# A hybrid decoder layer: w_in taken in 128 pieces with S5 and attention jobs between them, three homes for the power tables, x split out of PSUM

### What is the reference?

```python
h = rms_norm(x, norm1_w)                       # x: 256 tokens x 2048
z = h @ w_in                                   # w_in: 2048 x 8192, float32
u, q, k, v, g_ssm, g_attn = split(z)           # 1024 each, the gates 2048 each (sigmoid)
y_ssm  = s5_branch(u, ...)                     # 64 groups, 64 complex states, scan over 256 tokens, GELU, GLU
y_attn = diff_attention(q, k, v, positions)    # 8 heads, two softmaxes a head, RoPE, sub-norm
merged = g_ssm * (y_ssm @ w_proj_ssm) + g_attn * (y_attn @ w_proj_attn)
x = x + merged @ w_out
h2 = rms_norm(x, norm2_w)
x = x + hierarchical_moe(h2, ...)              # 32 experts, two for a token, SwiGLU of width 512
out = rms_norm(x, final_norm_w)
```

### Which lines change?

The list of TensorE, ScalarE and VectorE goes by piece and no more by chunk, and a quarter of stage A is four parts after four pieces. The transposes of x are loaded as four halves on two queues, take contiguous columns, and stand between the first pieces; ScalarE and VectorE make the high and low part straight from PSUM. The tables of powers have three places (one in xa, two in s3) where there was one. The small parameter loads go from SyncE's and ScalarE's queues to GpSimd's. GELU's steps stand in the attention rounds, the turning of both branches' outputs in the last pieces. Semaphores that repeated a count are gone, as are TensorE's waits on its own results.

```diff
-        bp = xa[:, 0:2048].rearrange("p (c q i m) -> p c q i m", c=2, q=QP, i=L)
+        bps = [xa[:, 0:2048].rearrange("p (c q i m) -> p c q i m", c=2, q=QP, i=L),
+               s3[:].rearrange("p (t x) -> p t x", t=2)[:, :, 1024:2048].rearrange("p c (q i m) -> p c q i m", q=QP, i=L),
+               s3[:].rearrange("p (t x) -> p t x", t=2)[:, :, 0:1024].rearrange("p c (q i m) -> p c q i m", q=QP, i=L)]
...
-        PE_A = (5, 6, 7, 8)
-        PE_C = (15, 17, 18, 20)
-        PE_QK = 20
-        PE_ROUND = 22
+        U0 = 20
+        A0 = 22
+        C0, CS = 66, 5
+        QK0 = C0 + 3 * CS + 2
+        R0 = QK0 + 4
+        OT0 = R0 + 36
+        YT0 = OT0 + 4
+        BP_HOME, CA_HOME = (0, 1, 2, 0), (2, 1, 0, 1)
...
-        BETWEEN = 1.9
+        BETWEEN = 1.5
...
-        win = blocks_of(a["w_in"][0], KT)
+        win = a["w_in"][0].rearrange("(k p) n -> p k n", k=KT)
...
+            sp.dma_start(ang[0:KT, 0:P], a["norm1_w"][0].rearrange("(k p) -> k p", k=KT)).then_inc(S["w1_in"], 16)
+            for h in range(2):
+                sp.dma_start(x_t[:, 0, h * W:(h + 1) * W], x_d[:, 0, h * W:(h + 1) * W]).then_inc(x_in[h], 16)
...
-                    sp.wait_ge(S["piece_used"], p - RAW + 1)
+                    wait_pieces(sp, p - RAW + 1)
...
-            load_c(act, 1, "ssm_c_im")
+            for h in range(2):
+                act.dma_start(x_t[:, 1, h * W:(h + 1) * W], x_d[:, 1, h * W:(h + 1) * W]).then_inc(x_in[h], 16)
...
+            def high_x(n):
+
+                act.wait_ge(S["v_ready"], n + 1)
+                for k in range(2):
+                    act.activation(ht_r[:, (2 * n + k) * T:(2 * n + k + 1) * T], pb[4 + n % 2][:, k * T:(k + 1) * T], ACT.Copy,
+                                   scale=w1c[:, 2 * n + k:2 * n + k + 1]).then_inc(S["hx_ok"], 1)
...
+            for n in range(7):
+                high_x(n + 1)
+                high_w(n)
...
+            for n, name in enumerate(("ssm_lambda_re", "ssm_lambda_im")):
+                src = a[name][0].rearrange("(g q r h) p -> q g r (h p)", g=4, q=NQ, h=2)
+                for q in range(NQ):
+                    pool.dma_start(p32[q * 8:(q + 1) * 8, n * P:(n + 1) * P], src[q]).then_inc(S["lam_in"], 16)
...
             load_c(pool, 0, "ssm_c_re")
+            load_c(pool, 1, "ssm_c_im")
...
+            def low_x0(n):
+
+                bank = v_bank()
+                v.wait_ge(S["hx_ok"], 2 * n + 2)
+                for k in range(2):
+                    kt = 2 * n + k
+                    ins = v.scalar_tensor_tensor(low_h(n)[0][:, k * T:(k + 1) * T], bank[:, k * T:(k + 1) * T], w1c[:, kt:kt + 1],
+                                                 ht_r[:, kt * T:(kt + 1) * T].bitcast(F32), ALU.mult, ALU.subtract)
+                ins.then_inc(S["v_free"], 1)
...
             for q in range(NQ):
-                if q:
-                    low_w_to(4 * (PE_A[q - 1] + 1) + 2)
-                    if q == 3:
-                        between[0] = 100.0
-                        rotate(0)
-                    between[0] = 4.0
-                    owed[0] = 0.0
-                    v.wait_ge(S["bp_used"], q)
...
+                if q >= 1:
+                    between[0] = 4.5
+                if q == 3:
+                    low_w_to(A0 + 3)
+                    v.wait_ge(S["a_ready"], N_UT + 5)
+                bp = bps[BP_HOME[q]]
...
+            for q in (1, 0):
+                used = 2 - q
+                low_w_to(A0 + 4 * used + 3)
+                v.wait_ge(S["a_ready"], N_UT + A_JOBS * used + 5)
+                c_quarter(q)
+            rotate(0)
...
+            x_turn(0)
+            x_turn(1)
+            for g in range(N_PIECE):
+                if g < 6:
+                    x_turn(g + 2)
+                w_in_piece(g)
+                if g == 7:
                     parameters()
...
+                if U0 <= g < U0 + 2:
+                    u_turn(2 * (g - U0))
+                    u_turn(2 * (g - U0) + 1)
+                if A0 <= g < A0 + 16:
+                    stage_a((g - A0) // 4, (g - A0) % 4)
+                c = g - C0
+                if 0 <= c < 4 * CS and c % CS < 2:
+                    stage_c(c // CS, c % CS)
...
```

More of the change, by code:

```diff
@@ L289, in hybrid_block @@
         w_full = [sem(f"piece{i}_full") for i in range(RAW)]
+        x_in = [sem(f"x_half{i}_in") for i in range(2)]
         block = ctx.enter_context(nc.Block())
-        PE_A = (5, 6, 7, 8)
-        PE_C = (15, 17, 18, 20)
-        PE_QK = 20
-        PE_ROUND = 22
+        U0 = 20
[6 more added lines that the diff above has]
+        BP_HOME, CA_HOME = (0, 1, 2, 0), (2, 1, 0, 1)
         A_JOBS = 7
-        LO_A0 = 2 + 4 + A_JOBS * NQ + NQ + 8 + 2 * 6
-        BETWEEN = 1.9
+        N_UT, N_A = 2 + 4, 2 + 4 + 7 * NQ
+        N_C = N_A + NQ
+        LO_A0 = N_C + 8 + 2 * 6
+        BETWEEN = 1.5
         def load_c(eng, n, name):
@@ L351, in _ @@
                              win[:, c * PK:(c + 1) * PK, b * BLK:(b + 1) * BLK]).then_inc(w_full[p % RAW], 16)
[L352 to L367, removed]
                 if p == RAW + 3:
@@ L513, in out_x, with parameters @@
                 return v.rearrange("p (a b c) -> p a b c", a=out_.shape[1], b=out_.shape[2])
[L515 to L530, removed]
+            def parameters(g):
+                if g == 7:
+                    act.wait_ge(S["pe_params"], 1)
+                    act.activation(dt_, ldt, ACT.Exp).then_inc(S["dt_done"], 1)
+                if g == 8:
+                    act.wait_ge(S["arg_done"], 1)
+                    act.activation(mag, nr, ACT.Exp).then_inc(S["mag_done"], 1)
+                    act.wait_ge(S["lsum_ok"], 1)
+                    act.activation(lamv[:, 2:4], lamv[:, 0:2], ACT.Exp).then_inc(S["lexp_ok"], 1)
+                if g == 9:
+                    act.wait_ge(S["arg_done"], 2)
+                    act.activation(ang[:, 192:288], ang[:, 96:192], ACT.Sin).then_inc(S["sin_done"], 1)
+                    act.activation(ang[:, 288:384], ang[:, 96:192], ACT.Sin, scale=0.5).then_inc(S["sin_done"], 1)
+                if g == 10:
+                    for c in range(2):
+                        a_job(ct[:, c].rearrange("p g q m -> p (g q m)"), BLK)
+                    act.wait_ge(S["a_free"], 2)
+                    act.wait_ge(S["cbd_zero"], 1)
+                if g in (11, 12):
+                    h = g - 11
                     rows = slice(64 * h, 64 * h + 64)
@@ L549, in block_out, with u_out @@
                                    scale=ss[:, 6 + t:7 + t]).then_inc(S["blk_free"], 1)
[L551 to L571, removed]
+            def u_out(n):
+                a_job(ut[:, 4 * n:4 * n + 4].rearrange("p g f j -> p (g f j)"), BLK)
@@ new lines, in stage_a @@
+            def stage_a(q, part):
+                if part < 2:
+                    for h in (2 * part, 2 * part + 1):
+                        a_job(bt[:, 2 * h:2 * h + 2].rearrange("p q c x -> p (q c x)"), BLK)
+                if part == 2:
+                    a_job(wp[:, q * 256:(q + 1) * 256], 256)
+                if part == 3:
+                    for c in range(2):
+                        n = aj[0]
+                        aj[0] += 1
+                        act.wait_ge(S["a_ready"], n + 1)
+                        src = pb[6 + n % 2][:].rearrange("p (q h j) -> p q h j", q=QP, h=2)
+                        for h in range(2):
+                            rows = slice(64 * h, 64 * h + 64)
+                            ins = act.activation(st_j[rows, 1:NJ + 1, c, q * QP:(q + 1) * QP].rearrange("p j q -> p q j"),
+                                                 src[rows, :, h, :], ACT.Copy)
+                        ins.then_inc(S["a_free"], 1)
@@ L573, in stage_c, with states_out @@
+            def states_out(n):
+                if n == 0:
+                    act.wait_ge(S["scan_ok"], 1)
+                    act.wait_ge(S["sbd_zero"], 1)
+                h, c = n // 2, n % 2
+                rows = slice(64 * h, 64 * h + 64)
+                act.activation(sbd[rows, c, h], st_j[rows, 0:NJ, c, :].rearrange("p j q -> p q j"), ACT.Copy,
+                               scale=1.0 - 2.0 * c).then_inc(S["sbd_ok"], 1)
             def stage_c(q):
                 if q == 0:
-                    act.wait_ge(S["scan_ok"], 1)
@@ L577, in stage_c @@
[L577 to L582, removed]
                     act.wait_ge(S["qk_rot"], 1)
@@ L616, in high, with round_turn_out @@
                 act.activation(r45_r[:, hi_slot(hc)], raw_half(hc)[0], ACT.Copy).then_inc(S["hi_ok"], 1)
+            def round_turn_out(r):
+                a_job(aT, BLK)
             def round_out(r):
[L620 to L628, removed]
[L629 to L649 removed]
@@ new lines, in round_out, with o_turn_out, y_turn_out @@
+                nh, t, h0 = (4, 0, 4 * r) if r < 2 else (2, 1, 2 * (r - 2))
+                a_job(oa[:, t, h0 * P:(h0 + nh) * P], nh * P)
+            def o_turn_out(n):
```

(197 more changed lines are left out.)

278 lines of the change are left out of this document (93 added, 185 removed).

### What did one profiled run look like?

How to read it: one execution, slowest core, us unless ns; L and a number is a source line. 1 busy time by engine, 2 the same in 40 slices (tenths; PEclk the granted TensorE clock), 3 DMA queues, 4 the chain that set the end, 5 groups by cost and what they waited for, 6 DMA issues and landing times.

```text
span 1775.6 us, 23467 instructions
## 1 busy us (share of the span) xinstructions
PE 1428.9 (80%) x8518; PEld 814.0 (46%) x8519; DVE 914.1 (51%) x1781; ACT 561.4 (32%) x780; POOL 27.3 (2%) x35
## 2 busy tenths in 40 slices
PE   5999997899989999978776777677677776767775
PEld 4777876777867777752222222222222222222221
DVE  4845586757685655544444444435355453535354
ACT  4533244346644333312221222222222222222222
POOL 1000000000000000000000000000000000000000
PEclk9977798999999998989999898989999989998997
DMA  5742164546446563659999999999969999999995
GB/s 183 185 109 82 60 210 136 169 147 187 155 130 213 162 226 133 237 211 402 417 419 417 419 417 418 417 418 418 417 270 420 416 419 416 420 416 419 417 419 226
DMA packets 144652, 522.59 MB, mean 294 GB/s; under 512 B 21856, under 2 KB 26400, under 8 KB 111200
## 3 DMA queue, kind: packets, MB, share of 16 engines
q1 hardware_dynamic: 142448, 520.40, 76.0%
q0 software_dynamic: 400, 1.32, 0.2%
q10 hardware_dynamic: 1760, 0.28, 0.1%
HBM read 515.41 MB, written 2.10 MB: 291 GB/s over the span
## 4 chain that ended last, share of the span: by engine, by line
PE 46%; DMA 39%; DVE 7%; ACT 4%; issue 3%; SPq 1%; ACTq 1%; DVEq 0%; PEldq 0%
DMA r<-in_expert_w_up 38%; PE pb L1436 17%; PE pb L1590 11%; PE pb L1737 7%; PE pb L1771 2%; PE pb L1482 2%; DVE ring_r L793 1%; PE pb L1704 1%; PE pb L1472 1%; PE pb L1785 1%; SPq L441 1%; PE pb L1575 1%; ACTq L307 1%; PE pb L1786 1%; ACT L708 1%
## 5 line engine op out<-in xcount | busy, mean ns | idle before, releaser
L1436 PE MATMUL pb<-ring_r,ht_r 128*128 128x512 f32 x1024 | 330.7, 405 | 20.2 <-DVE ring_r L793 16.5
L1436 PEld LDWEIGHTS pb<-ring_r,ht_r 128*128 128x128 f32 x1024 | 196.5, 195 | 71.6 <-issue 16.2
L484 ACT ACTIVATE ring_r<-ring 128x1024 fp32r<-128x1024 f32 x128 | 134.7, 1058 | 198.5 <-PE pb L1436 155.0
L793 DVE TENSOR_TENSOR ring_r<-ring,ring_r 128x1024 fp32r<-128x1024 f32 x128 | 154.6, 1222 | 77.1 <-ACT ring_r L484 54.1
L1348 DVE TENSOR_TENSOR xa<-xa,pb 128x512 f32<-128x512 f32 x264 | 169.1, 681 | 10.2 <-PE pb L1786 10.0
L1785 PE MATMUL pb<-z_r,ht_r 128*128 128x512 f32 x264 | 125.9, 477 | 43.6 <-PE pb L1771 22.1
L712 ACT ACTIVATE z_r<-pb 128x512 fp32r<-128x512 f32 x132 | 78.8, 597 | 247.1 <-PE pb L1771 247.1
L1341 DVE TENSOR_TENSOR ypk_r<-pb,z_r 128x512 fp32r<-128x512 f32 x132 | 91.3, 692 | 125.6 <-ACT z_r L712 125.6
L1737 PE MATMUL pb<-r,ht 128*32 128x512 f32 x528 | 86.2, 784 | 75.3 <-DMA r<-in_expert_w_up 75.3
L1737 PE MATMUL pb<-ring,ht 128*32 128x512 f32 x1056 | 126.3, 595 | 9.6 <-DMA ring<-in_expert_w_up 9.6
L1785 PEld LDWEIGHTS pb<-z_r,ht_r 128*128 128x128 f32 x264 | 52.2, 198 | 177.5 <-DVE xa L1348 109.8
(11 more groups left out here) (320 smaller groups left out, 1851.9 us busy)
## 6 DMA issues: line engine op xcount, KB each, us to landing
ring<-in_w_in SPq DMA_DIRECT2D x128, 512.0 KB, 3.8
s<-in_expert_w_gate SPq DMA_DIRECT2D x32, 2048.0 KB, 21.6
ring<-in_expert_w_gate SPq DMA_DIRECT2D x32, 2048.0 KB, 23.4
ring<-in_expert_w_up SPq DMA_DIRECT2D x32, 2048.0 KB, 25.6
r<-in_expert_w_up SPq DMA_DIRECT2D x32, 2048.0 KB, 26.9
r<-in_expert_w_down SPq DMA_DIRECT2D x32, 2048.0 KB, 23.3
ring<-in_expert_w_down SPq DMA_DIRECT2D x32, 2048.0 KB, 23.1
ring<-in_w_out SPq DMA_DIRECT2D x8, 2048.0 KB, 7.6
```

Source lines behind the costliest of these rows:

```text
L484: act.activation(ring_r[:, hi_piece(p)], ring[:, raw_piece(p)], ACT.Copy).then_inc(S["whi_ok"], 1)
L793: v.tensor_tensor(ring_r[:, raw_piece(p)], ring[:, raw_piece(p)], ring_r[:, hi_piece(p)].bitcast(F32), ALU.subtract).then_inc(S["wlo_ok"], 1)
L1436: ins = pe.matmul(pb[b0 + t][:], x_, w_[:, kk, :], start=(kt == 0 and j == 0), stop=(kt == KT - 1 and j == 2))
```

### What were the times without the change?

| | us |
| --- | --- |
| median of 3 runs | 1777.14 |
| lowest and highest run | 1770.13, 1778.79 |
| the profiled execution, its own time | 1777.3 |
| its span in the profile | 1775.6 |
| TensorE matmul busy | 1428.9 |
| VectorE busy | 914.1 |
| ScalarE busy | 561.4 |

### What did the forecast say?

The prediction took TensorE's list to bound the first 541 us and summed 8 us (start), 10 us (low-part waits and turns) and 5 us (stage C) to 23 us off 1777, so 1754 us; range 1732 to 1780 us.

### What happened to the run time?

Change in run time: -0.54%.

The changed kernel takes 1765.59 us (median of seven runs, 1764.3 to 1766.51) against 1775.12 us for the kernel before in runs beside it: a ratio of 0.9946, 95% interval 0.9931 to 0.9961. That is 9.5 us faster; 23 us were forecast.

A forecast was written before the change was run, and what follows sets the result against it.

The forecast's parts named there:

- VectorE's low parts of w_in: First 541 us: GELU in the rounds and shorter spacing take 10 us off TensorE's low-part waits and the turns at the end.
- the clock: TensorE's clock around stage A's small matmuls: stays about as it was, the same matmuls only dealt out; nothing counted.
- The start: Up to the first w_in piece: x in halves on two queues, split from PSUM, first piece at about 13 us; 8 us won.
- the loads on GpSimd's queue feared: After piece 7: some 35 serial small loads stall TensorE at the parameters; with later waits 30 us, about 1784 us; slower 0.13.
- Stage C: TensorE's 9.9 us wait for the states: two C tables made ahead of the scan, but more low parts in it; 5 us.
- GELU in the attention rounds and the end of w_in: Last 50 us of the first 541: GELU in the rounds cuts TensorE's waits, part of the 10 us with spacing and turns.

### Why was the prediction wrong?

The direction was right, the size was not: 23 us were forecast and 9.5 measured. The step that failed is the one on VectorE's low parts of w_in: the forecast took 10 us off TensorE's waits for them and off the turns at the end. TensorE waited 16.5 us for them before and 46.7 us after. A second term was put at nothing: the clock was to stay as it was, and stage A's small matmuls became 19.4 us shorter. That the kernel came out faster is in part luck, as these two large terms, neither of which the forecast had, went opposite ways.

**The main cause.** The changed program of VectorE has too few low parts of w_in in hand when it turns to other work. In the parameter steps, in the two tables for stage C that it makes only after TensorE has used the table that stood in their place, and at the start of the scan, TensorE runs dry: 10.9 us between 40 and 75 us and 26.7 us in stage A. A long wait costs twice, as the piece behind it runs slowly: behind the wait of 14.0 us the granted clock was 0.50 and a piece took 5.4 us instead of 2.8. With three low parts made before the parameters, and nothing else changed, the kernel took 1723.0 us instead of 1765.6 and the wait 14.6 us instead of 46.7; with three more low parts before each of VectorE's waits in stage A as well it took 1713.6 us, the wait was 8.8 us and the w_in matmuls took 375.8 us instead of 388.8. These two account for 50.9 of the 52.0 us between the two kernels. So a gain more than twice the forecast was there, and it was given back as waits and as slow matmuls behind them.

**The start (8 us forecast): right.** Loading x in halves on two queues and splitting it from PSUM brought the first w_in matmul from 27.37 to 14.92 us, where about 13 was expected, and the first block of 512 columns (block 0) out 7.7 us earlier.

**The parameters (nothing forecast, the loads on GpSimd's queue feared): the fear was right in place and wrong in cause.** The second block took 10.9 us longer than before, which took back the whole start. GpSimd had issued all its small loads by 22.45 us, and neither TensorE nor VectorE waited for one of them. TensorE waited for low parts that stood in VectorE's program behind ScalarE's parameter work; when three of them were made ahead the stretch fell from 34.6 to 23.3 us, with the loads where they were.

**The clock ("stays about as it was"): wrong, to the good.** The prediction had the low clock in its rows and counted nothing for it, as the same small matmuls are only dealt out over more pieces. Dealt out, the 128x64 and 128x32 products together took 29.8 us instead of 49.2; the granted clock of that stretch rose from 0.70 to 0.84. The waits hid a part of this: with those for low parts in stage A gone (three low parts more before the parameters and before each of VectorE's waits in stage A) TensorE was busy throughout stage A, its granted clock there was 0.98, and the third to fifth block took 111.9 us instead of 145.0. With the last two parts of each quarter of stage A put side by side again the 128x64 products went from 14.7 to 25.4 us. But TensorE with shorter jobs asks for pieces sooner, and VectorE was not ready: side by side the kernel took 1758.2 us, 7.4 us less than the changed kernel, because the wait for low parts fell by 15.3 us. This is why the shorter jobs show as only 5.6 us in the stretch of stage A. "TensorE: Matmul & The Clock Gate" of the Trainium skill (section "What's actually happening") has two rates, 1.2 and 2.4 GHz; the trace agrees, as the profile grants 0.50 behind the wait of 14.0 us and 1.00 soon after, and as a quarter's 32 products of 128x64 took 7.08 us before and 3.52 us after.

**Stage C (5 us forecast): right, undersized.** Its wait for the states fell from 9.9 to 2.4 us, and the ninth block, in which its first job stands, took 30.4 us instead of 39.3. No run put this part of the change back, so which of its steps did it is not shown.

**GELU in the attention rounds and the end of w_in (part of the 10 us): wrong in size.** The last four blocks took 107.9 us in the kernel before and 106.6 in the changed one. The low parts held TensorE for 5.6 us in the last 65 us of w_in before and for 4.3 us after. Of the 9 us of idle time that the prediction read off the busy share of 494 to 544 us these 5.6 are one part; 2.9 are waits in the turns, which stand behind w_in (its last matmul ends at 535.9 us and not at 541), and these fell to 1.2. So 3.0 us were won there, and a new wait of 3.7 us, for the first low part of the dense products, came behind the turns.

**The spacing counter and the pieces in hand.** VectorE's counter, which spaces its low parts, is no longer set to zero after catching up and stands at -7.7 us when the second C table starts. Set to zero again, and nothing else changed, the waits in stage A fell from 26.7 to 19.3 us and the kernel took 1753.6 us. With three more pieces in hand at each of VectorE's waits and the counter's values as in the changed kernel, these waits were gone. So the counter is the smaller part.

**What stays open.** The x loads, the small loads on GpSimd and the semaphores that are gone were not put back one by one, so what each earns is not shown; nor is why stage A's 128x32 products fell from 21.0 to 15.1 us, as these stayed short with the last two parts side by side.

### What carries over to other kernels?

A list that is walked in order by one engine and fed by another needs pieces in hand before every step in which the feeder waits for the walker or for a third engine: count the microseconds of that step against the pieces that are ready. When the walker gets faster, the feeder's order has to be made again; else the gain comes back as a wait, as here, and the work behind a long wait may run at a lower clock too. And an idle share of an engine is not the wait that one has in mind: ask the waits of that stretch by releaser before pricing it.

### What did the runs show of the hardware?

The same small loads cost the issuing queue very different times. Eight loads of 32 KB each (ssm_c_im) took ScalarE's queue 12.60 us in the kernel before, and GpSimd's 4.83 us in the changed kernel; the first line is the kernel before, the second the changed one. They also stand at different times and beside other loads, so that the queue alone makes the difference is not shown.

```profile
1.75 12.60 ACTq L307 DMA_DIRECT2D ypk<-in_ssm_c_im  x8
```

```profile
17.62 4.83 POOL L316 DMA_DIRECT2D ypk<-in_ssm_c_im  x8
```

The Trainium skill, "Trainium Kernel Development and Optimization" (section "Key Constraints"), says that issuing from several engines saves only the issuing time, as all queues run on the same 16 DMA engines. The trace agrees as far as it goes: what moving the loads is seen to win is ScalarE's time. In the changed kernel its own issuing ends at 2.19 us, and its first work starts at 9.71 us, when the first transposes of x are done, instead of at 14.38.

A w_in piece between small matmuls kept them fast: the 128x64 products of stage A took 273 ns on the mean behind a piece and 391 ns with the two parts side by side, right behind the 128x32 products. The piece itself can then start slowly: in the changed kernel the one behind the 128x32 products took 4.42 us at 118.62 us, at a granted clock of 0.60, and the next one 2.84 us at 1.00. TensorE had not waited there; it had been busy with the small matmuls.
